# Eight-token diagonal blocks of a triangular solve inverted on VectorE, three pieces in three slots

**Profile.** The page is one execution under the profiler, slowest core; times in us unless marked ns, Lnnn a source line. Parts: engine busy times, 40 slices in busy tenths (PEclk is TensorE's granted clock), DMA queues, the critical chain, the costliest instruction groups (busy, mean ns, idle before and its releaser), DMA issues. The chain is left out here.

```text
span 918.4 us, 15619 instructions; the slowest of 8 cores (915.4 to 918.4 us)
## 1 busy us (share of the span) xinstructions
PE 883.2 (96%) x6160; PEld 741.2 (81%) x6160; DVE 518.4 (56%) x1070; ACT 396.7 (43%) x935; POOL 310.2 (34%) x250
## 2 busy tenths in 40 slices
PE   5899999999999999999999999999999999999997
PEld 3567878887888788788878887887878889999996
DVE  5373576358446725763583467258533422398886
ACT  6236442735274354527442743554273411233323
POOL 3743433145143314331450433143303000055553
PEclk9999999999999999999999999999998999999999
DMA  8303002000211200020002102000204828789993
GB/s 248 124 23 116 24 24 92 24 24 24 92 34 37 89 27 25 24 92 24 25 24 92 46 25 92 24 24 1 70 1 144 273 92 278 272 278 325 317 323 111
DMA packets 21848, 91.91 MB, mean 100 GB/s; under 512 B 3088, under 2 KB 4368, under 8 KB 16016
## 3 DMA queue, kind: packets, MB, share of 16 engines
q1 hardware_dynamic: 21776, 90.92, 29.8%
HBM read 90.38 MB, written 0.52 MB: 99 GB/s over the span
## 5 line engine op out<-in xcount | busy, mean ns | idle before, releaser
L305 PE MATMUL psum<-n_hi,w_hi 128*128 128x512 f32 x512 | 232.1, 453 | 14.4 <-DVE n_lo L1171 10.2
L305 PE MATMUL psum<-n_hi,w_lo 128*128 128x512 f32 x512 | 203.5, 397 | 0.0
L305 PE MATMUL psum<-n_lo,w_hi 128*128 128x512 f32 x512 | 203.4, 397 | 0.0
L305 PEld LDWEIGHTS psum<-n_hi,w_hi 128*128 128x128 f32 x512 | 97.9, 191 | 29.7 <-issue 15.4
L305 PEld LDWEIGHTS psum<-n_hi,w_lo 128*128 128x128 f32 x512 | 96.8, 189 | 23.7
L305 PEld LDWEIGHTS psum<-n_lo,w_hi 128*128 128x128 f32 x512 | 98.0, 191 | 12.6 <-issue 2.6
L250 POOL TENSOR_TENSOR w_lo<-w_raw,w_hi 128x1024 fp32r<-128x1024 f32 x31 | 78.7, 2539 | 81.5 <-ACT w_hi L244 81.5
L558 ACT ACTIVATE R<-psum 64x256 f32<-64x256 f32 x96 | 36.3, 378 | 134.5 <-PE psum L519 133.8
L270 PE MATMUL psum<-n_own,wo 128*128 128x130 f32 (+1 forms) x640 | 82.2, 277 | 1.9 <-DMA wo<-w_own 1.9
L1379 PEld LDWEIGHTS psum<-scratch,ring 128*128 128x128 f32 x704 | 81.8, 190 | 2.0 <-issue 0.5
L1379 PE MATMUL psum<-scratch,ring 128*128 128x130 f32 x704 | 82.2, 275 | 0.3 <-DVE scratch L1525 0.3
(11 more groups left out here) (254 smaller groups left out, 1565.6 us busy)
## 6 DMA issues: line engine op xcount, KB each, us to landing
ring<-w_tail SPq DMA_DIRECT2D x45, 1024.0 KB, 6.8
wo<-w_own SPq DMA_DIRECT2D x40, 512.0 KB, 6.0
w_raw<-w_frame SPq DMA_DIRECT2D x32, 512.0 KB, 3.4
scratch<-x_t SPq DMA_DIRECT2D x16, 256.0 KB, 8.6
x_own<-x_t SPq DMA_DIRECT2D x1, 520.0 KB, 12.4
nfw<-norm_f SPq DMA_DIRECT2D x1, 512.0 KB, 3.2
out<-scratch SPq DMA_DIRECT2D x2, 256.0 KB, 2.2
taps<-ffn_conv SPq DMA_DIRECT2D x1, 66.0 KB, 3.4
```

The lines of the kernel that those rows point to most:

```text
L305: mm = pe.matmul(gemm_bank[half], w[U % 2][:, k, :], a[:, k, halves(half)], start=(k == 0 and j == 0), stop=(k == KB - 1 and j == 2))
```

**Timings so far.**

| | before |
|---|---|
| measured median | 920.5 us |
| the profiled execution, its own time | 920.16 us |
| its span on the slowest core | 918.4 us |
| TensorE busy | 883.2 us (96%) |
| VectorE busy | 518.4 us (56%) |
| ScalarE busy | 396.7 us (43%) |
| GpSimd busy | 310.2 us (34%) |
| mean granted clock of the 8 cores | 0.992 to 0.997 |

**Computes.**

```python
L = jnp.where(strict, jnp.einsum('bhncd,bhnsd->bhncs', k_beta, k) * decay, 0.0)
rhs = jnp.concatenate([v_beta, k_beta * jnp.exp(g)[..., None]], axis=-1)
sol = lax.linalg.triangular_solve(L, rhs, left_side=True, lower=True, unit_diagonal=True)
...
v_new = u_i - jnp.einsum('bhcd,bhde->bhce', w_i, S)
```

**Patch.** The doubling now begins at level 3, with 8x8 diagonal blocks that VectorE inverts by elimination. In slot 9 it transposes the quadrants of 32 rows, masks and sums out the 8x8 blocks (64 columns for the 8 chunks), in slots 10 and 11 it eliminates three rows each, and then spreads the inverse into Y. Each elimination is a shuffle over partitions, a product and a subtraction of 64 columns, each behind the one before. TensorE loses the eight transposes of slot 11 and the levels 1 and 2, which also take four slots out of the sequence. The parts of the slots 9 and 10 rise to 3 and 5, and slot 11 gets the next head's three own units, which stood in slots 30 to 32, beside the recurrence over the chunks. The merge gates beside the last head get 16 of their steps in each slot up to 12, and their evictions go ahead of the delta rule in the slot.

```diff
-LEVELS = 7
+BASE = 8
+FIRST_LEVEL, LEVELS = 3, 7
...
-    return (frame(SB_K) + frame(DN_V) + frame(DN_K)
-            + [(DN_Q, None, None), (DN_G, None, None), (SB_Q, None, None)] + frame(SB_V))
+    own = [(u, None, None) for u in (DN_Q, DN_G, SB_Q)]
+    return frame(SB_K) + frame(DN_V)[:8] + own + frame(DN_V)[8:] + frame(DN_K) + frame(SB_V)
...
-PARTS_IN_SLOT = [4, 3, 4, 1, 1, 1, 0, 1, 0, 2, 2, 2,
-                 1, 2, 2, 2, 2, 2, 2, 2, 2, 2, 2, 0,
+PARTS_IN_SLOT = [4, 3, 4, 1, 1, 1, 0, 1, 1, 3, 5, 3,
+                 2, 2, 2, 2, 2, 2, 2, 1,
                  1, 1, 1, 1, 1, 1, 1, 1, 1, 1, 1, 1, 1, 1, 1, 1, 1, 1, 1, 1, 1, 1, 1, 1, 1, 0]
...
+OWN_SLOT = 11
...
+            if t == own_slot(h) and h < HEADS:
+                if h:
+                    pe.wait_ge(delta_vec, step(h - 1, D_DVE, "L1"))
+                for u in (DN_Q, DN_G, SB_Q):
+                    own_products(pe, own_unit(h, u), QOWN if u == DN_Q else OWN, n1_own)
...
-                if t != done + 1 or h == HEADS:
+                if t != own_slot(h) + (0 if h else 1) or h == HEADS:
...
-            if t == 11:
-                pe.wait_ge(delta_vec, step(h, D_DVE, "at"))
-                pe.wait_ge(delta_act, step(h, D_ACT, "eg"))
-                pe.wait_ge(delta_pool, step(h, D_POOL, "C0"))
-                for i in (0, 1):
-                    turn(i, dbank[i], C0)
             level, part = level_at(t)
             if part == 0:
-                pe.wait_ge(delta_vec, step(h, D_DVE, f"Y{level - 1}" if level > 1 else "y1"))
+                pe.wait_ge(delta_vec, step(h, D_DVE, f"Y{level - 1}" if level > FIRST_LEVEL else "y"))
                 pe.wait_ge(delta_pool, step(h, D_POOL, f"C{level}"))
-                if level > 1:
+                if level > FIRST_LEVEL:
                     pe.wait_ge(delta_act, step(h, D_ACT, f"K{level - 1}"))
+                else:
+                    pe.wait_ge(delta_vec, step(h, D_DVE, "at"))
+                    pe.wait_ge(delta_act, step(h, D_ACT, "eg"))
...
+            def blocks(tile):
+                return tile.rearrange("p (n c) -> p n c", n=TB)
+
+            def eliminate(j):
+
+                lanes = [b * BASE + j for b in range(4) for _ in range(BASE)]
+                v.wait_ge(delta_vec, step(h, D_DVE, f"base{j + 1}"))
+                v.stream_shuffle(pivot, inverse, lanes).then_inc(delta_vec, 1)
+                v.wait_ge(delta_vec, step(h, D_DVE, f"row{j}"))
+                v.tensor_tensor(blocks(lifted), blocks(pivot), blocks(coef)[:, :, j:j + 1].to_broadcast([P, TB, BASE]),
+                                ALU.mult).then_inc(delta_vec, 1)
+                v.wait_ge(delta_vec, step(h, D_DVE, f"part{j}"))
+                v.tensor_tensor(inverse, inverse, lifted, ALU.subtract).then_inc(delta_vec, 1)
+
+            if t == 9:
+                v.tensor_copy(inverse, base_diag[:, :])
+                v.wait_ge(delta_vec, step(h, D_DVE, "L1"))
+                for g in range(4):
+                    quad = slice(32 * g, 32 * (g + 1))
+                    last = v.transpose(quads[quad, :], dec[quad, :].rearrange("p (n g c) -> p n g c", n=TB, g=4)[:, :, g, :])
+                last.then_inc(delta_vec, 1)
+                v.wait_ge(delta_vec, step(h, D_DVE, "turned"))
+                v.tensor_tensor(picked.rearrange("p (n b c) -> p n b c", n=TB, b=4),
+                                quads.rearrange("p (n b c) -> p n b c", n=TB, b=4),
+                                own_of_quad[:, :, :].unsqueeze(1).to_broadcast([P, TB, 4, BASE]), ALU.mult).then_inc(delta_vec, 1)
+                v.wait_ge(delta_vec, step(h, D_DVE, "blocks"))
+                v.tensor_reduce(blocks(coef), picked.rearrange("p (n b c) -> p n c b", n=TB, b=4), mybir.AxisListType.X,
+                                ALU.add).then_inc(delta_vec, 1)
+                v.wait_ge(delta_vec, step(h, D_DVE, "U"))
+                v.tensor_tensor(blocks(inverse)[:, :, BASE - 1], blocks(inverse)[:, :, BASE - 1], blocks(coef)[:, :, BASE - 1],
+                                ALU.subtract).then_inc(delta_vec, 1)
+            if t == 10:
+                for j in range(BASE - 2, 3, -1):
+                    eliminate(j)
             if t == 11:
-                for i in (0, 1):
-                    v.wait_ge(delta_products, step(h, D_PE, f"y{i}"))
-                    v.tensor_tensor(Y.rearrange("p (r n b s) -> p n b r s", r=2, n=TB, s=2)[:, 4 * i:4 * i + 4],
-                                    identf[:, :].rearrange("p (b r s) -> p b r s", r=2, s=2).unsqueeze(1)
-                                    .to_broadcast([P, TB // 2, P // 4, 2, 2]),
-                                    dbank[i].rearrange("p (n b r s) -> p n b r s", n=TB // 2, r=2, s=2),
-                                    ALU.subtract).then_inc(delta_vec, 1)
+                for j in range(3, 0, -1):
+                    eliminate(j)
+                v.wait_ge(delta_vec, step(h, D_DVE, "base1"))
+                for r in (0, 1):
+                    last = v.tensor_tensor(
+                        Y[:, halves(r)].rearrange("p (n b c) -> p n b c", n=TB, c=BASE),
+                        blocks(inverse).unsqueeze(2).to_broadcast([P, TB, P // (2 * BASE), BASE]),
+                        own_block[:, :].rearrange("p (b r) -> p r b", r=2)[:, r].unsqueeze(1).unsqueeze(3)
+                        .to_broadcast([P, TB, P // (2 * BASE), BASE]), ALU.mult)
+                last.then_inc(delta_vec, 1)
...
-            slot = [8, 8, 11] + [LEVEL_SLOT + 2 * n - 5 for n in range(3, LEVELS)]
-            for level in [n for n in range(LEVELS) if slot[n] == t]:
-                if level == 0:
+            slot = {3: 8, 4: 8, 5: LEVEL_SLOT + 1, 6: LEVEL_SLOT + 3}
...
+                if h < HEADS - 1:
+                    pe.wait_ge(own_read, OWN_UNITS * (h + 2))
...
-                steps, slots = GATES * KB, MERGE_SLOT - LAST_SLOTS
-                first, last = (max(0, min(steps, steps * (u - LAST_SLOTS) // slots)) for u in (t, t + 1))
+                steps, slots, early = GATES * KB, MERGE_SLOT - LEVEL_SLOT, 2 * KB * (LEVEL_SLOT - LAST_SLOTS)
+                first, last = (2 * KB * max(0, u - LAST_SLOTS) if u <= LEVEL_SLOT else
+                               min(steps, early + (steps - early) * (u - LEVEL_SLOT) // slots) for u in (t, t + 1))
...
-                        vec_delta(v, HEADS - 1, t)
-                        vec_attn(v, HEADS - 1, t)
                         for g in gates_read(t):
                             v.wait_ge(own_done, FIRST_GATE + g + 1)
                             normed(v, gates[:, g, :], own_bank(FIRST_GATE + g, OWN), OWN, own_read)
+                        vec_delta(v, HEADS - 1, t)
+                        vec_attn(v, HEADS - 1, t)
```

More of the change, by code:

```diff
@@ L42 @@
 LEVEL_SLOT = 12
-CHUNK_SLOT = LEVEL_SLOT + 2 * (LEVELS - 1)
+CHUNK_SLOT = LEVEL_SLOT + 2 * (LEVELS - FIRST_LEVEL)
 NORM_SLOT = CHUNK_SLOT + 3 * 8
@@ L70, with own_slot @@
 HALF_DONE = {(u, half): t for (u, half, k), t in zip(PARTS, PART_SLOT) if k == 7}
-OWN_DONE = {u: t for (u, half, k), t in zip(PARTS, PART_SLOT) if half is None}
+OWN_SLOT = 11
 CONV_START = {(u, half): HALF_DONE[u, half] + 1 for u in (DN_V, DN_K) for half in (0, 1)}
-Q_CONV = max(OWN_DONE[DN_Q] + 1, CONV_START[DN_K, 1] + DN_TAPS)
+FIRST_OWN_SLOT = HALF_DONE[DN_K, 1] + 1
+Q_CONV = max(FIRST_OWN_SLOT + 1, CONV_START[DN_K, 1] + DN_TAPS)
+def own_slot(h):
+    return OWN_SLOT if h else FIRST_OWN_SLOT
 def delta_steps():
-    pe = ["k0", "k1", "q", "gk0", "gk1", "gq", "v0", "v1", "kk0", "kk1", "qk", "y0", "y1"]
+    pe = ["k0", "k1", "q", "gk0", "gk1", "gq", "v0", "v1", "kk0", "kk1", "qk"]
     act = ["sqk", "lnk", "sqq", "lnq", "rk", "ck", "kd0", "kd1", "eg", "eD", "eT", "vb0", "vb1"]
-    dve = ["gk", "gc", "gq", "nb", "D0", "D1", "T", "L0", "L1", "at", "cq", "y0", "y1"]
-    pool = [f"C{level}" for level in range(LEVELS)]
-    for level in range(1, LEVELS):
+    dve = ["gk", "gc", "gq", "nb", "D0", "D1", "T", "L0", "L1", "at", "cq", "turned", "blocks", "U"]
+    pool = [f"C{level}" for level in range(FIRST_LEVEL, LEVELS)]
+    for j in range(BASE - 1, 0, -1):
+        dve += [f"row{j}", f"part{j}"] * (j < BASE - 1) + [f"base{j}"]
+    dve += ["y"]
+    for level in range(FIRST_LEVEL, LEVELS):
         pe += [f"P{level}", f"X{level}", f"Y{level}"]
@@ L103 @@
 SILUS = numbered(["v0", "v1", "k0", "k1", "q", "g"])
-CONVS = numbered([f"{name}{j}" for name in ("v0", "v1", "k0", "k1") for j in range(DN_TAPS)])
+CONVS = numbered([f"{name}{j}" for name in ("v", "k") for j in range(DN_TAPS)])
 def step(h, table, name):
@@ L159, in build @@
         sv = sb("sv", [P, TB, P])
+        quads, picked = X[:, 0:256], X[:, 256:512]
+        coef, inverse, pivot, lifted = (X[:, HALF + 64 * i:HALF + 64 * (i + 1)] for i in range(4))
         keep, beta = C1, X
@@ L182, in build @@
         same_query = cq[:, 0:32 * (SLICES - 1) + HALO]
-        level_mask = sb("level_mask", [P, LEVELS, P], BF16)
+        level_mask = sb("level_mask", [P, LEVELS - FIRST_LEVEL, P], BF16)
```

(67 more changed lines are left out.)

**Forecast.** The prediction took TensorE to bound the kernel: 920.5 us, less 40 (5.0 us a head for 8 heads), plus 5 for TensorE's new waits, gives about 885 us, between 872 and 898.

**Outcome.** Change in run time: +3.3%.

The changed kernel takes 950.6 us (median of 4 runs, 949.2 to 952.7) where the kernel before takes 920.8 us: a ratio of 1.0326, 95% interval 1.0313 to 1.0338. It is slower by 30 us. The forecast was 885 us, between 872 and 898.

The account below looks back on a forecast made before the run.

Parts of the forecast that it names:

- TensorE sets the time, and what leaves it leaves the span, unless a new wait comes: Stretch over one head: TensorE busy 74.28 of 75 us, VectorE 41.48, so work taken off TensorE shortens the span.
- Two levels and eight transposes are worth 5.0 us a head: TensorE's solve: two levels at 2.4 us and slot 11's transposes at 1.1 make 5.9 us; less a sixth for overlap, 5.0.
- The base takes VectorE some 7 us, 8 or 9 with evictions, and TensorE waits 0 to 1.5 us: VectorE's base against some 9.5 us of TensorE cover; wait at the third own unit, 5 us in all.
- Nothing in the sum for the clock: TensorE's clock behind the new wait: the prediction has no term for it.
- Nothing in the sum for the place that the own units left: Beside the recurrence over the chunks, which the own units left: the prediction has no term for new waits there.
- The last head gains about as much as the others should, 5 us: Last head, covered by gate products instead of own units: expected to gain about as much as the others.
- The way to the other side: Base on VectorE: dependent steps of 0.6 instead of 0.2 us, TensorE waiting some 7 us a head, about 936 us; slower 0.05.

**Why the prediction was wrong.**

The main cause: TensorE runs three own units for the next head (the products for q, the gate and the attention q) while VectorE computes the base, the inverse of the 8x8 diagonal blocks. The third unit uses the PSUM bank of the first, and VectorE evicts the first only behind the whole base, so TensorE stands idle for 4.8 us in each of 7 heads (33.4 us), and restarts at half its clock, which costs another 2.5 us a head. With that one eviction moved ahead of the last of the three pieces of the base, and nothing else changed, a head takes 82.5 us instead of 88.5, counted from its first products to the next head's; with the kernel before it took 83.9.

- *TensorE sets the time, and what leaves it leaves the span, unless a new wait comes.* Borne out, with the new wait as the condition it named: TensorE's idle time rose by 46.2 us, and 46.1 us of that are waits that the kernel before did not have. With the eviction moved, and the long wait with it, a head is 1.4 us shorter than before the change.
- *Two levels and eight transposes are worth 5.0 us a head.* Near. With the eviction early, 82.5 = 83.9 - x + 1.4 (wait for the base) + 1.8 (waits beside the recurrence) gives x = 4.6 us, as what is left over. The starts in the trace agree: 1.83 us a level, twice, and 0.79 us for the transposes make 4.5 us. The prediction had taken off a sixth for overlap, where its own row (0.79 us beside a duration of 1.04) shows a quarter.
- *The base takes VectorE some 7 us, 8 or 9 with evictions, and TensorE waits 0 to 1.5 us.* The step that failed first: a term of the sum, 0.7 us a head, that measured 4.8. From its first copy to the spread of Y the base took 12.2 us, one eviction of 0.7 included, and with those that stand between it and the eviction TensorE waits for, 14.0 us (186.6 to 200.6). The four transposes took 1.78 us where I reckoned 1.2, the sum 0.63 instead of 0.3, the 18 short steps 4.7 instead of 3.6 (0.26 each). The copy of 64 columns, which the estimate left out, took 1.15 us, and the mask product 1.98 us where I reckoned 0.3, because GpSimd ran its block masks and a weight split at the same time: with GpSimd held back until the base was done they took 0.19 and 0.43 us, and the wait fell from 4.8 to 2.2 us. What TensorE had to do meanwhile was well sized: I said 9.5 us, and it ran for 9.4 us (186.6 to 196.0), so the wait is about 14.0 less 9.4. The wait I had right in kind and place, at the third unit for the first one's eviction, but it was 4.8 us and not 0.7.
- *Nothing in the sum for the clock.* A term put at nothing without a reason. Behind the idle 4.8 us the granted clock was 0.50 for 6 us, and the third unit took 3.81 us. With 17 products that nothing reads put in the place of the wait it took 2.02 us, the clock stayed at 1.00, and a head took 86.0 us instead of 88.5, with 3.9 us more work for TensorE.
- *Nothing in the sum for the place that the own units left.* Put at nothing too. Beside the recurrence over the chunks TensorE now waits 1.8 us a head for its state and for two tensors of the attention, 12.7 us in all; with the own units put back there two of the three waits were gone and the third had halved, 2.4 us of the 12.7, while another of 4.4 us had come.
- *The last head gains about as much as the others should, 5 us.* Wrong, with little weight: from its first products to the end the kernel takes 245.9 us instead of 247.3, a gain of 1.4 us, and TensorE has one wait of 5.1 us for its own queue there (3.7 before).
- *The way to the other side.* The prediction gave it 1 in 20: a wait of some 7 us a head, from short steps of 0.6 us, and 936 us. It had the right place and the wrong reason. The steps took 0.26 us, but a wait of 4.8 us and 2.5 us of clock cost those 7 us all the same, and the waits beside the recurrence are most of what took the time past 936.

The sum per head is then -4.6 + 4.8 + 2.5 + 1.8 = +4.5 us, against +4.6 measured as the mean over the cores (88.5 less 83.9); times 7 it is 32 us, and the ends give back 2 to 3. The prediction had -5.0 + 0.7. The 4.6 us that the change spares are fitted to the kernel with the early eviction and the 2.5 us to the one with the added products, so the sum checks that they fit together, and not each by itself.

What stays open: whether the kernel with the early eviction would be faster as a whole. Its cores that kept their clock ended at 899 to 910 us, those of the kernel before at 912 to 921 us, but the slowest core was 0.7% slower (929.1 beside 922.0 us in the second of two sets of executions, 941.6 beside 936.9 in the first); in the profiled executions pairs of cores ran at a granted clock of 0.81 for 160 us or more from about 690 us on. The changed kernel itself was not run again beside these.

**What to carry to other kernels.**

Where one engine is filled to 99%, price a change by where that engine first has to wait, and follow that wait through the other engine's whole order: an eviction that ends 14.0 us behind the start of a chain, with 9.4 us of TensorE work to cover it, is a wait of 4.6 to 4.8 us. Leave a margin for an engine whose operations share time with GpSimd's, and put evictions that free a bank ahead of long chains. An idle gap of TensorE can cost more than its length, here half as much again for one of 4.8 us and nothing more for one of 1.4; and work moved to cover one gap uncovers the place it came from.

**What the runs showed of the hardware.**

- VectorE's operations with both inputs in SBUF, and a plain copy of 64 columns, ended 0.2 to 0.3 us behind GpSimd's operation: the copy at 187.8 us, GpSimd's first mask (two of them took 2.46 us from 186.39 us) near 187.6; the mask product at 191.5, GpSimd's weight split (188.81 and 2.41 us) at 191.2. Transposes (0.435 us each) and the sum (0.63 and 0.64 us) took the same with GpSimd at work and without. The Trainium skill, "SBUF — State Buffer", Who interferes with whom, says that a VectorE instruction with two SBUF inputs contends with a GpSimd instruction that reads SBUF, that a copy can contend too, and that the pair of ports they share is an exclusive lock; these runs agree, 1.98 us for the mask product with GpSimd at work and 0.43 us without, 1.15 and 0.19 us for the copy.
- The clock fell to 0.50 behind an idle time of 4.8 us in all 7 heads, on all 8 cores; behind one of 3.5 us and one of 2.2 us in 5 or 6 of the 7, depending on the core; and behind one of 1.4 us in none. Behind the 4.8 us it came back some 6 us after work had begun again, behind the 2.2 us sooner (0.97 on average from 198 to 200 us, with work since 194 us).
- A granted clock of 0.81 held on pairs of cores for some 160 us from 680 to 710 us on (the early eviction, 690 to 850 us on six cores in its second trace), for some 100 us from about 830 us to nearly the end (the added products, cores 0 to 3 in their first trace), or for both. By their mean clocks (0.97 or less where the other pairs had 0.99) the kernel before had it in 3 of 13 executions of the second set, the early eviction in all 12 and the added products in all 4. The Trainium skill, "TensorE: Matmul & The Clock Gate", Seeing it yourself, tells of a limiter that takes a whole die to 13/16 of the clock under dense products; the value agrees (0.81), but here it took pairs: cores 0 and 1 kept 0.99 in an execution in which cores 2 and 3 of their die had 0.96 as their mean. Why the denser kernels met it more often was not tried.
